# Own-token scores of the samples' latent attention: two 32-column strips in place of one 64-column tile

## The diff under test

The 64 stationary columns are taken as two halves of 32, each written to its own 32 PSUM partitions. Both halves read the same 8 moving columns. The order is: both halves of the first channel tile, both of the second, both of the rotated channels; the last one raises the semaphore.

```diff
                 for c in range(2):
-                    mm(o, QL[:, c, NS * b:NS * b + NS], ckvT[:, c, tk], c == 0, False)
-                mm(o, QR[64:96, b, :], ckvT[64:96, 2, tk], False, True).then_inc(S["ml_s"], 1)
+                    for r0 in (0, 32):
+                        mm(o[r0:r0 + 32], QL[:, c, NS * b + r0:NS * b + r0 + 32], ckvT[:, c, tk], c == 0, False)
+                for r0 in (0, 32):
+                    q = mm(o[r0:r0 + 32], QR[64:96, b, r0:r0 + 32], ckvT[64:96, 2, tk], False, True)
+                q.then_inc(S["ml_s"], 1)
```

## What the kernel has to compute

```python
s = (jnp.einsum('bqhc,blc->bhql', ql, ckv_all)
     + jnp.einsum('bqhr,blr->bhql', qr, krope_all)).astype(jnp.float32) * scale
s = jnp.where(key_rows[None, :] <= rows[:, None], s, -jnp.inf)
p = jax.nn.softmax(s, axis=-1)
return jnp.einsum('bhql,blc->bqhc', p.astype(ckv_all.dtype), ckv_all)
```

## Baseline

| | us |
|---|---|
| time, median of 3 runs | 2462.15 (2455.76 to 2462.39) |
| profiled execution, its own time | 2461.18 |
| span of the profiled execution | 2459.3 |
| TensorE matmul busy (PE) | 2403.8 (98%) |
| TensorE weight load busy (PEld) | 2019.7 (82%) |
| VectorE busy (DVE) | 1303.6 (53%) |
| ScalarE busy (ACT) | 562.6 (23%) |

### One profiled run, no edit

One profiled execution on the slowest core, in us unless ns is written; L12 is line 12 of the kernel. 1 busy time (PEld: TensorE's weight loads), 2 busy tenths in 40 slices (PEclk: granted clock), 3 DMA queues, 4 the chain that ended last, 5 costly groups with the idle time before them and its releaser, 6 DMA issues.

```text
span 2459.3 us, 57379 instructions
## 1 busy us (share of the span) xinstructions
PE 2403.8 (98%) x25348; PEld 2019.7 (82%) x25348; DVE 1303.6 (53%) x2825; ACT 562.6 (23%) x1237; POOL 67.7 (3%) x92
## 2 busy tenths in 40 slices
PE   8999999999999999999999999999999999999998
PEld 7999966766766778999999999667667677799998
DVE  5663553455533573765376635544555336546654
ACT  2110231134422232111021102311344222231111
POOL 0000000000000110000000000000000002000000
PEclk9999999999999999999999999999999999999999
DMA  8767672243986563666857586622549874536775
GB/s 278 247 190 241 205 257 85 72 160 141 403 311 218 163 225 131 198 211 205 257 187 239 174 258 221 226 71 72 185 160 401 302 231 160 204 115 215 245 210 156
DMA packets 260871, 505.89 MB, mean 206 GB/s; under 512 B 9808, under 2 KB 198736, under 8 KB 245648
## 3 DMA queue, kind: packets, MB, share of 16 engines
q1 hardware_dynamic: 251920, 330.77, 40.6%
q0 software_dynamic: 8704, 171.45, 19.4%
HBM read 491.89 MB, written 140.85 MB: 257 GB/s over the span
## 4 chain that ended last, share of the span: by engine, by line
PE 88%; DMA 5%; DVE 2%; ACT 2%; issue 1%; PEld 1%; POOL 0%; SPq 0%; DVEq 0%; POOLq 0%; ACTq 0%
PE ps L803 84%; PE ps L806 5%; DMA big<-in_cache_swa_k_dram 3%; DMA ring<-in_w_in_dram 1%; DMA h<-in_cache_mla_ckv_dram,pidx 1%; PEld ps L803 1%; DVE reg L2261 0%; ACT reg L1999 0%; DMA ring<-in_cache_mla_krope_dram,pidx 0%; DMA reg<-in_cache_mla_krope_dram,pidx 0%; DVE reg L2335 0%; ACT big L2085 0%; ACT reg L2085 0%; DVE ring L2940 0%; ACT reg L2138 0%
## 5 line engine op out<-in xcount | busy, mean ns | idle before, releaser
L803 PE MATMUL ps<-reg 128*128 128x160 f32 (+11 forms) x4648 | 501.8, 291 | 1.9 <-DVE reg L2340 1.6
L803 PEld LDWEIGHTS ps<-reg 128*128 128x128 f32 (+5 forms) x4648 | 442.5, 162 | 33.4 <-issue 23.3
L803 PE MATMUL ps<-reg,ring 128*128 128x160 f32 (+2 forms) x3072 | 455.7, 305 | 0.0
L803 PE MATMUL ps<-h,ring 128*128 128x320 f32 (+3 forms) x2016 | 440.4, 373 | 10.4 <-ACT h L1796 8.4
L803 PEld LDWEIGHTS ps<-reg,ring 128*128 128x128 f32 (+1 forms) x3072 | 426.4, 189 | 11.3 <-issue 0.7
L803 PEld LDWEIGHTS ps<-h,ring 128*128 128x128 f32 (+2 forms) x2016 | 322.9, 189 | 92.8 <-issue 19.8
L803 PE MATMUL ps<-ring,h 64*64 64x512 f32 (+5 forms) x2816 | 249.8, 429 | 7.6 <-ACT reg L1999 2.8
L803 PE MATMUL ps<-big,ring 128*128 128x160 f32 (+2 forms) x1824 | 199.9, 279 | 0.5
L803 PEld LDWEIGHTS ps<-big,ring 128*128 128x128 f32 (+2 forms) x1824 | 189.0, 172 | 13.1 <-issue 7.0
L803 PEld LDWEIGHTS ps<-ring,h 64*64 64x64 f32 (+2 forms) x2816 | 120.5, 136 | 65.1 <-issue 47.4
L803 PE MATMUL ps<-big,reg 32*64 32x256 f32 (+8 forms) x2144 | 128.1, 346 | 1.2 <-issue 1.1
(11 more groups left out here) (341 smaller groups left out, 2681.0 us busy)
## 6 DMA issues: line engine op xcount, KB each, us to landing
out_o_swa_k_s_dram<-in_cache_swa_k_dram POOLq DMA_DIRECT2D x16, 4080.0 KB, 16.1
out_o_swa_v_s_dram<-in_cache_swa_v_dram POOLq DMA_DIRECT2D x16, 4080.0 KB, 15.2
ring<-in_w_in_dram SPq DMA_DIRECT2D x30, 2048.0 KB, 8.9
ring<-in_f_wd_dram SPq DMA_DIRECT2D x32, 1408.0 KB, 7.0
ring<-in_f_wg_dram SPq DMA_DIRECT2D x42, 1024.0 KB, 5.7
ring<-in_f_wu_dram SPq DMA_DIRECT2D x42, 1024.0 KB, 8.9
big<-in_cache_swa_k_dram SPq DMA_DIRECT2D x32, 1024.0 KB, 8.7
ring<-in_cache_swa_v_dram SPq DMA_DIRECT2D x32, 1024.0 KB, 7.3
```

The costliest lines, as they stand in the source:

```text
L803: return pe.matmul(out, lhsT, rhs, start=first, stop=last, skip_group_check=True)
```

## Measured

Run time stayed within half a per cent, up by 0.39%.

The changed kernel takes 2469.45 us (median of 22 runs, 2456.72 to 2480.88), the kernel before 2460.52 us (22 runs, 2452.16 to 2466.41). The ratio is 1.0039, 95% interval [1.0026, 1.0052]: slower by about 9 us, where 2460.5 us had been forecast with a range up to 2467 us.

What follows compares the result with a forecast made beforehand. The prediction took TensorE to bound the kernel where the change acts. Saving 0.13 us in each of sixteen calls, 2 us in all, gave about 2460 us; it predicted 2460.5 us, range 2455 to 2467 us.

Steps and rivals of the forecast that it cites:

- That the place is bound by TensorE, and gains there reach the end: First layer's samples: matmuls busy 102.31 of 105 us, VectorE 70.82 us, so own-token gains or losses reach the end nearly whole.
- That the stake is 7.8 us, the sum of all calls: Own-token scores: sixteen calls of 0.49 us make 7.8 us, 0.3% of the time, the bound on any direct gain.
- That narrow tiles on different columns overlap, at about 30 ns an instruction: Own-token matmuls: twelve at about 30 ns take 0.36 us a call, 0.13 us less, 2 us in all.
- The strongest way to the other side, that strips do not overlap and cost 7.8 us: Own-token matmuls: twelve take twice 0.49 us, adding 7.8 us, giving 2470 us; chance of slower by over 0.3%: 0.08.
- That an earlier or later semaphore for VectorE does not matter: End of the own-token scores: the semaphore coming a little earlier or later for VectorE should not matter; no size given.

## Afterwards

### Why the prediction was wrong

The forecast was 2460.5 us with a range of 2455 to 2467 us; the changed kernel took 2469.45 us against 2460.52 us of the kernel before, a ratio of 1.0039 [1.0026, 1.0052]. Set against the 2462.15 us of the three runs known at the time, the forecast meant a gain of 1.6 us; what came was a loss of 9 us.

**The main cause.** The change puts twelve more instructions (six matmul instructions and their weight loads) into each of its sixteen calls. TensorE's instructions arrive in packets of 256, and the additions move all later code against the packets. A score phase is the 288 instructions of one sample's scores against the cached keys, which TensorE runs at 14 ns an instruction (4.07 us). In the changed kernel several packets end near the end of such a phase; TensorE finishes one of them in about 3.8 us, before the next is there, and stands still. In the latent-attention stages of the two layers these stand-stills rose from 1.4 us (0.29 and 1.10) to 4.9 us (0.22, 2.21, 1.04 and 1.39), what the score phases take over 4.07 us at full clock rose from 2.7 to 7.4 us, and the two stages went from 155.0 to 162.3 us; in a second profile of each kernel the stages took 156.0 and 161.6 us. About 3 us of the stages' growth is time at half clock (below), and the shorter calls gave some 1.4 us back. With the changed kernel's code moved by 64 instructions, through sixteen overwritten matmuls put once ahead of the first call, the kernel took 2459.98 us, ratio 0.9998 [0.9979, 1.0017], and its stage in layer 1 took 75.4 us, not 82.0; the stage in layer 0 did not become shorter (81.6 us against 80.3).

**That the place is bound by TensorE, and gains there reach the end.** True as to the engine: VectorE was busy 60 us of each stage of 77 to 82 us, before and after. But "bound by TensorE" was read as "bound by the work of its matmuls". The share of 97% busy hid that TensorE already stood still for instructions in the kernel before, for 0.29 us in the stage of layer 0 and 1.10 us in that of layer 1.

**That the stake is 7.8 us, the sum of all calls.** This is the step that failed. The 16 x 0.49 us were called the bound on any direct gain, and harm was bounded by the same sum (2470 us at worst), with the range ending below it at 2467 us. The effect on everything behind the calls was put at nothing without a reason: the two stages grew by 7.3 us in the first pair of profiles and by 5.6 us in the second. One more stand-still, of 1.38 us at a packet's beginning, appeared in both profiles of the change in an earlier stage of layer 1 that the diff does not touch, and in neither of the kernel before. Together these are 8.7 and 7.0 us. The profiled executions as a whole differ by only 4.4 and 2.1 us, because other waits, which vary from one execution to the next, went the other way. The largest of them is a wait at about 770 us, after which the clock stood at 0.50 for 6.8 us in the kernel before and at 1.00 in the changed one. Here is its row in the kernel before and then in the changed kernel, first pair (in the second pair the wait was 5.9 and 5.3 us):

```profile
772.41 5.41 PE L803 MATMUL ps<-ys,ring 128*128 128x320 f32 x10 [5.93 <-issue]
```

```profile
767.21 2.93 PE L803 MATMUL ps<-ys,ring 128*128 128x320 f32 x10 [1.57 <-ACT big L2040]
```

That the 9 us between the medians are these same 7 to 8.7 us is therefore argued and not shown. What is shown is the direction and that moving the code takes the loss away.

**That narrow tiles on different columns overlap, at about 30 ns an instruction.** This step was right: twelve instructions take 0.39 us, 33 ns each, against the 0.36 us forecast, and save 0.10 us a call or 1.6 us in all, where 2 us were forecast.

**The strongest way to the other side, that strips do not overlap and cost 7.8 us.** It named a time near the measured one (2470 us) by luck, for a reason that is false: the twelve instructions take 0.39 us a call and not twice 0.49. Where the calls kept the 64-column tile and three overwritten matmuls brought them to the same instruction count, the kernel took 2472.45 us, ratio 1.0061 [1.0037, 1.0084], with stalls at the same samples (4 and 7 of both layers); 3.7 us of the loss are the longer calls, 0.72 us instead of 0.49.

**That an earlier or later semaphore for VectorE does not matter.** No run here isolates it. TensorE's wait for the first exponentials of each layer grew in the first pair of profiles (2.35 to 2.84 us and 2.27 to 3.16 us), but in the second pair it grew in one layer and shrank in the other (2.26 to 2.65 us and 2.53 to 1.47 us), so no steady effect is seen.

**The clock.** The prediction had no term for it. In the changed kernel TensorE stood idle for 2.84 us, waiting for exponentials; about 1 us after it went on, its granted clock fell to 0.50 (1.2 of 2.4 GHz) for 3.4 us. These rows of the changed kernel's trace show it; in the stretches the clock is the column before the last two, and the last stretch is a score phase at full clock:

```profile
849.15 1.09 PE L806 MATMUL ps<-cst,reg 128*128 128x128 f32 x8 [2.84 <-ACT ring L2143]
```

```profile
849.15:850.20 1.05, 1.05 (x9) 0.96 (x9) 1.02 (x3) 0.57 (x2) 0.00 (x0) 0.99 0.09 39
850.20:853.60 3.40, 3.40 (x66) 2.18 (x72) 3.20 (x9) 0.95 (x3) 0.00 (x0) 0.50 0.02 5
853.60:858.00 4.40, 4.40 (x127) 3.25 (x116) 2.75 (x7) 0.00 (x0) 1.88 (x2) 1.00 0.22 39
882.10:885.50 3.40, 3.40 (x129) 2.94 (x136) 2.21 (x7) 0.85 (x3) 0.00 (x0) 1.00 0.63 260
```

66 matmuls fit into 3.4 us where 129 do at full clock, so such a stretch costs about 1.6 us. The mean granted clock of the stages fell from 1.00 to 0.98 in layer 0 and from 0.98 to 0.96 in layer 1, some 1.6 us in each. The clock did not fall after every idle time: after 2.35 us at the same place in the kernel before and after the 2.21 us at 898.26 us in the changed one it stayed at 1.00. Whether the stand-stills for instructions bring the additional stretches at half clock is not shown.

The Trainium skill, "Runtime: NRT & Kernel Launch", section "Instruction fetch mechanics", states that an engine's instructions are refilled in blocks of 16 KiB, or 256 instructions, by a DMA queue of the engine's own, and that crossing such a boundary is "mostly hidden". The packets of this trace agree with the block size (3.29 MB in 201 packets). That the crossing is mostly hidden holds for most of the 201 packets, but 7 of them show a stand-still of 0.2 to 2.2 us in the changed kernel; here the measurement decides.

### What to carry to other kernels

Where an engine issues hundreds of short instructions without a wait (here 288 at 14 ns each), its instruction supply can be what it waits for: look for idle time put down to "issue" inside runs of like matmuls, and see whether it always falls at the same remainder of the instruction's number by the packet's count. Then a small edit is priced not only by its own time but by how it moves the code behind it: here twelve instructions a call cost 0.3 to 0.4%, and moving the same code by 64 instructions took that back. Moving it by 40 took it out of one layer only, so the distance that helps has to be tried. Before an effect of a few microseconds is put down to an edit's idea, time the kernel once more with a few harmless instructions put ahead of it.

### What the runs showed of the hardware

- The first instruction of a new packet ran 2.2 to 2.5 us after its transfer started, at the late packet of every profile; the transfer itself took 0.9 to 1.0 us of that. All 46 idle times over 0.2 us on TensorE that no wait precedes, in eight profiles, end at such a first instruction.
- In all eight profiles the packets came at most one ahead of need: TensorE reached packet beginning n, counted from 0, when n or n + 1 transfers had ended, and at each of the 46 idle times exactly n.
- The stalls repeat from execution to execution at the same instruction, with other lengths: 2.21 and 1.94 us, 1.39 and 0.35 us in two profiles of the changed kernel.
- Two 32-column strips of 8 moving columns overlap: 33 ns an instruction against 70 to 105 ns on one 64-column tile. A run of 8 such instructions took 0.23 us before the next work began (899.22 to 899.45 us), four on one 64-column tile 0.28 us.
